# The first attention's dense fill work placed on 48 places, in front of and behind each pair's turns, in place of 24 in front

**Profile.** How to read it: one execution, slowest core, us unless ns; L and a number is a source line. 1 busy time by engine, 2 the same in 40 slices (tenths; PEclk the granted TensorE clock), 3 DMA queues, 4 the chain that set the end, 5 groups by cost and what they waited for, 6 DMA issues and landing times. The chain is left out here.

```text
span 2275.0 us, 27313 instructions
## 1 busy us (share of the span) xinstructions
PE 2133.8 (94%) x11287; PEld 1710.6 (75%) x11287; DVE 1058.8 (47%) x1701; ACT 663.8 (29%) x1057; POOL 819.6 (36%) x429
## 2 busy tenths in 40 slices
PE   4999989989999999988998889999998999999998
PEld 3887778866676768977655778888887678888886
DVE  1113575582666666579974641111127664111114
ACT  3223323325545455631113430000103542000011
POOL 1421103331444444338000044544544144554553
PEclk7999999989999999998999999999999999999999
DMA  9232122442111111121211123322322222223322
GB/s 301 64 106 91 56 75 81 125 130 74 56 38 38 38 37 52 61 77 49 65 46 38 38 82 100 96 93 93 103 90 86 93 93 75 93 93 103 101 84 83
DMA packets 183114, 187.41 MB, mean 82 GB/s; under 512 B 25728, under 2 KB 162256, under 8 KB 182864
## 3 DMA queue, kind: packets, MB, share of 16 engines
q1 hardware_dynamic: 173040, 175.42, 25.1%
q10 hardware_dynamic: 9376, 8.16, 1.3%
q0 software_dynamic: 576, 2.10, 0.2%
HBM read 183.56 MB, written 2.10 MB: 82 GB/s over the span
## 5 line engine op out<-in xcount | busy, mean ns | idle before, releaser
L3070 POOL TENSOR_TENSOR weights_lo<-weights_raw,weights_hi 128x2048 fp32r<-128x2048 f32 (+1 forms) x101 | 457.0, 4525 | 867.7 <-ACT weights_hi L1466 671.6
L732 PE MATMUL ring<-input_hi,weights_hi 128*128 128x512 f32 x784 | 305.6, 390 | 4.2 <-POOL weights_lo L3070 4.1
L734 PE MATMUL ring<-input_hi,weights_lo 128*128 128x512 f32 x784 | 305.3, 389 | 0.0
L733 PE MATMUL ring<-input_lo,weights_hi 128*128 128x512 f32 x784 | 305.2, 389 | 0.0
L2896 DVE CAST weights_hi<-weights_raw 128x2048 fp32r<-128x2048 f32 (+1 forms) x72 | 87.6, 1216 | 366.2 <-PE ring L734 173.9
L3057 POOL TENSOR_TENSOR h_w<-h_p 128x512 f32<-128x512 f32 x56 | 75.6, 1349 | 307.4 <-PE ring L1050 168.2
L732 PEld LDWEIGHTS ring<-input_hi,weights_hi 128*128 128x128 f32 x784 | 147.2, 188 | 36.3 <-issue 5.9
L1023 PE MATMUL obank<-acts,weights_raw 128*128 128x512 f32 x384 | 170.9, 596 | 0.0
L734 PEld LDWEIGHTS ring<-input_hi,weights_lo 128*128 128x128 f32 x784 | 147.2, 188 | 30.5
L733 PEld LDWEIGHTS ring<-input_lo,weights_hi 128*128 128x128 f32 x784 | 147.2, 188 | 30.2
L1035 PE MATMUL obank<-weights_raw,acts 128*128 128x256 f32 x640 | 142.7, 380 | 0.0
(11 more groups left out here) (471 smaller groups left out, 4408.6 us busy)
## 6 DMA issues: line engine op xcount, KB each, us to landing
weights_raw<-in_w_ada SPq DMA_DIRECT2D x24, 1024.0 KB, 5.3
weights_raw<-in_ffn_w_gate SPq DMA_DIRECT2D x22, 1024.0 KB, 5.4
weights_raw<-in_ffn_w_up SPq DMA_DIRECT2D x22, 1024.0 KB, 5.4
weights_raw<-in_ffn_w_down SPq DMA_DIRECT2D x16, 1024.0 KB, 5.0
weights_raw<-in_w_in_c SPq DMA_DIRECT2D x12, 1024.0 KB, 5.3
weights_raw<-in_w_in_ab SPq DMA_DIRECT2D x9, 1024.0 KB, 7.7
weights_raw<-in_w_in_c SPq DMA_DIRECT2D x16, 512.0 KB, 5.2
weights_raw<-in_ev_w_in SPq DMA_DIRECT2D x8, 1024.0 KB, 5.5
```

The lines of the kernel that those rows point to most:

```text
L732: pe.matmul(o, hi[:, k, ms], xh[:, k, t0:t0 + n], start=k == 0, stop=False)
L733: pe.matmul(o, hi[:, k, ms], xl[:, k, t0:t0 + n], start=False, stop=False)
L734: last = pe.matmul(o, lo[:, k, ms], xh[:, k, t0:t0 + n], start=False, stop=k == KD - 1)
L3070: pool.tensor_tensor(W_LO[slot][:, 0:kt, :], WR[:, slot, 0:kt, :], w_hi[:, 0:kt, :], ALU.subtract).then_inc(sem("w_lo"), 1)
```

**Old kernel.**

| | before |
|---|---|
| time, median of 3 | 2276.39 us |
| profiled execution | 2276.94 us, span 2275.0 us |
| TensorE (PE) busy | 2133.8 us, 94% |
| VectorE (DVE) busy | 1058.8 us, 47% |
| stretch of the first attention, 218 to 480 us: PE busy | 236.92 of 262 us |
| the same stretch: DVE busy | 160.26 us |
| granted clock, 320 to 340 us | 0.74 |
| granted clock, 340 to 400 us | 1.00 |

**Reference program.**

```python
q, k, v, g_a, xb, b_g, c_g, g_b = split_cols(modulate(x, shift, scale) @ w_in, widths)
hc = modulate(xc, shift_c, scale_c)
qc, kc, vc, g_ac, xbc, b_gc, c_gc, g_bc = split_cols(hc @ w_in, widths)
...
o_a = window_attention(q, k, heads(v, A_KV_HEADS), kc, vc, sink)
o_b = b_g * short_conv(c_g * xb, conv_w)
y = jnp.concatenate([o_a * jax.nn.silu(g_a), o_b * jax.nn.silu(g_b)], axis=-1) @ w_out
x_new = layer_norm(DEEPNORM_ALPHA * x + gate * y, ln_g, ln_b)
o_ac = context_attention(heads(qc, A_HEADS), kc, vc, sink)
```

**Patch.** The list of units is laid out by the sum of the units' costs (1320 in units of a 256-column matmul with its load); each unit goes, whole, to the place in which its middle falls. Before, 24 places, each the event in front of a pair's turns. After, 48: place 2p is in front of pair p's turns and place 2p+1 behind them.

```diff
-        A_PLACES = 24
+        A_PLACES = 48
         a_costs = [fill_cost(u) for u in a_woven]
         AB_FILL = {}
         for u, unit in enumerate(a_woven):
             place = min(A_PLACES - 1, A_PLACES * (2 * sum(a_costs[:u]) + a_costs[u]) // (2 * sum(a_costs)))
-            AB_FILL.setdefault(2 * place, []).append(unit)
+            AB_FILL.setdefault(place, []).append(unit)
```

**Outcome.** The edit cost 1.4% of the run time.

The changed kernel takes 2307.51 us (median of 4 runs, 2304.16 to 2313.24) against 2276.02 us (4 runs, 2274.0 to 2276.39): ratio 1.0145, 95% interval 1.0133 to 1.0158. It is 31.5 us slower; 2296 us, 20 us slower, had been forecast.

The account below looks back on a forecast made before the run. TensorE was taken to bound the stretch, idle for only 25 of 262 us. New waits of 34 us less 12 saved made 22 us slower, less some 2 us for late copies: 2296 us, range 2282 to 2312 us.

Parts of the forecast that it names:

- the price of idle time: In the first attention's TensorE stretch: the net added waits cost only their own length, 22 us less some 2 us.
- 34 us of new waits: Before the turns, TensorE waits for scaled probabilities: 18.7 + 11 + 4.2 = 34 us over the first sixteen pairs.
- a lower clock: On TensorE in this stretch: longer idle may lower its granted clock, 0.74 in one slice; the range's upper end.
- The window of 4.1 us: Between a five-key-block pair's values product and first turn: 4.1 us to fill, 0.6 us less with four blocks.
- the way to the other side: Softmax with less VectorE work ahead runs faster, new waits stay under 8 us: about 2271 us; faster given 0.08.
- A context unit in front leaves 1.2 us: Before the turns of pairs 2, 5, 8, 11, 14: 24 matmuls fill 2.9 us, leaving a 1.2 us wait.
- A mod (a row of the modulation) in front leaves 3 us: Before the turns of pairs 3, 6, 9, 12: it fills 1 us, leaving 3 us; 11 us in all.
- The last eight pairs are about covered: In the last eight pairs, of two key blocks: one y unit in front about covers the softmax.
- 12 us saved after the turns: After the turns, scores wait 13.7 us for late bank copies; a unit there hides the copies, saving 12 us.
- The rival that units behind the turns hurt the next pair: Bank evictions on VectorE and weight rounding on ScalarE delay the next softmax; five units moved forward would give 2300 us.

**Why the prediction was right on the mechanism and short by a third.**

**The main cause.** For each pair of heads TensorE makes the scores, waits for the softmax, and then transposes the scaled probabilities (the "turns"). The change moves dense work that covered this softmax to behind the turns. Five of the 24 pairs are left with nothing in front, and TensorE waits 3.65 to 4.36 us in each, 20.2 us together. All waits of the turns for the scaled probabilities are 32.7 us, where before there were none. Moving just the dense units of those five pairs (24 matmuls of 512 columns each, a "latent unit") back to the front, with the rest of the new layout kept, took 2282.4 us against 2307.5 with the change, and the waits were 11.9 us.

**The step that failed: the price of idle time.** The forecast's sum took 34 us of new waits, less 12 and 2 us saved, and priced the net 20 us as idle time alone; a lower clock was named only as the upper end, at no price. TensorE's idle time did grow by about that, 19.3 us from the first scores to the last output tile, but the same products also took 12.0 us longer, at a granted clock of 0.93 against 0.97. These two make the 31.3 us by which that stretch grew, and the kernel takes 31.5 us more. After a wait of 4.36 us ten turns took 2.40 us where they take 1.25, and a latent unit 7.5 us, not 5.6. With TensorE kept at transposing an identity matrix in the waits (the "dummies"), the kernel took 2298.9 us, 8.6 us less than with the change alone, and in its profiled execution the clock from the first scores to the last turns was 0.99, where the change has 0.92. The Trainium skill, in TensorE: Matmul & The Clock Gate, section "What's actually happening", says that the default state is throttled and that activity releases the throttle; this case's trace agrees, with 0.77 in the 15 us about the wait and 1.00 in the same stretch with the dummies.

**The window of 4.1 us: right.** It was read off one pair as the time from the end of the values product to the end of the first scaling (the lines themselves give 4.0). Measured in the three pairs of five key blocks with an empty front: 4.36, 4.35 and 4.15 us; in the two of four blocks 3.65 each (forecast 3.5). So the way to the other side that the forecast allowed, that a softmax with less VectorE work ahead of it would run faster and keep the new waits under 8 us, did not come. The forecast's own sums were slipped: three at 4.1 and two at 3.5 are 19.3, not 18.7, and the five pairs with a context unit (24 matmuls of 256 columns) come to 4.8, not 4.2.

**A context unit in front leaves 1.2 us: right.** Measured 1.08, 1.08 and 1.09 us with five key blocks; 0.53 and 0.59 with four.

**A mod (a row of the modulation) in front leaves 3 us: too large.** The four pairs waited 0 (one that also has a gate row), 1.56, 1.56 and 1.23 us, 4.4 in all against 11 forecast. I had put the mod at 1 us. Its own products took 1.6 us, and it does not just fill: its second product waits for the bank of the first score tile, and that wait (0.97 and 0.98 us in the two pairs that then waited 1.56) stands inside the window. Those waits are listed under the mod (3.4 us in all, 2.5 before), not under the turns.

**The last eight pairs are about covered: wrong by 4 us.** Two of them, with one output tile in front, waited 1.69 and 1.65 us. In both a tiny add of the softmax on VectorE, which takes 0.16 us in most pairs, took 2.28 and 2.63 us and ended when work of GpSimd did (at 429.4 and 441.0 us):

```profile
424.66 4.72 POOL L3085 TENSOR_TENSOR ab_out_lo<-a_y,ab_out_hi 128x1024 fp32r<-128x1024 f32 x2 [2.87 <-ACT ab_out_hi L1591]
427.12 2.28 DVE L2260 TENSOR_TENSOR small<-small 128x2 f32<-128x2 f32 x1
...
436.42 4.58 POOL L3070 TENSOR_TENSOR weights_lo<-weights_raw,weights_hi 128x2048 fp32r<-128x2048 f32 x1 [7.04 <-ACT weights_hi L1466]
438.38 2.63 DVE L2260 TENSOR_TENSOR small<-small 128x2 f32<-128x2 f32 x1
```

The same add took 4.37 us in the run with nine units put back in front, again up to the end of GpSimd's work, and made its longest wait of 3.4 us. Why the one holds the other was not tested.

**It is partly luck that the sum of 34 us was met by 32.7:** the 6.6 us too much for the mods and the 3.8 us missing in the last eight pairs cancelled for the most part.

**12 us saved after the turns: too small.** The scores' waits for late banks fell from 19.5 to 2.9 us, and the 2.5 us of turns waiting for VectorE went too. But a new wait came, not foreseen: a context unit behind the turns waits twice for 2.3 us until VectorE, busy with a convolution piece, has emptied the bank of the one in front. Splitting two units here does not end the competition for the bank, it moves it. With this, net idle time up to the last turns came to 20.4 us, where 34 - 12 - 2 = 20 was forecast: again by errors of opposite sign.

**The rival that units behind the turns hurt the next pair** (their banks are emptied, and the next weights rounded, ahead of its softmax) is refuted as a main cause: with nine units put back in front and the context units still split the kernel took 2279.3 us, 0.15% over the kernel before. It may have a part in that 0.15%, and in the 0.35% of the run with five put back; the trace of that run has a span of 2274.9 us, as before has, and is its fastest execution, so it doesn't show what the slower ones lost.

**What to carry to other kernels.**

In this kernel filler work was worth what it covered, not how evenly it lay. In each round, measure the window from the last product that doesn't depend on the softmax to the release of the next one that does (here 4.1 us), and put at least that much in front of the wait; only the surplus may go elsewhere. Whole units of 5.5 us on places of half that size leave some places empty, so look at the fullest and the emptiest place, not the mean. When TensorE gets a new wait of some microseconds, add the slower matmuls behind it to the price: here another 60% (12.0 on 19.3 us).

**What the hardware showed that was not expected.**

- Over a third of the loss (12.0 of 31.3 us) was slower matmuls, and the clock moved with small edits: leaving out two adds of 0.43 us per pair on VectorE went with a granted clock of 0.97 instead of 0.92 from the first scores to the last turns in the new layout, and of 0.98 instead of 0.96 in the old one. In the new layout 11.1 us of that stretch's shortening were busy time and only 8.8 us idle time. Each is one profiled execution, that of the new layout the fastest of five.
- A wait of 1.56 us was once followed by turns at about half speed, and once not. In the timeline of the change:

```profile
268.91 2.40 PE L843 MATMUL ring<-tables,a_probs 128*128 128x128 f32 x10 [1.56 <-DVE a_probs L2272]
...
313.93 1.31 PE L843 MATMUL ring<-tables,a_probs 128*128 128x128 f32 x10 [1.56 <-DVE a_probs L2272]
```

So the last wait alone doesn't tell the clock of what follows; which idle time counts was not isolated.
- The kernel before is itself not at full clock here (0.96, with 0.61 from 330 to 340 us). Whether fillers in its own waits would pay was not tried.
- A 0.16 us add on VectorE took 2.28, 2.63 and 4.37 us where it met GpSimd work of 4.6 to 4.7 us, ending with it each time, while another VectorE instruction under the same GpSimd work kept its usual time (a reduction at 436.96 us took 0.43). Which pairs of instructions do this was not isolated.
